# Eight least used experts as four fp32 pairs in the column halves of TensorE, interleaved with the all-token experts

## What was changed

The three all-token experts stay, and the five most used of the others keep the path above ("large"). The eight least used become four pairs. In a pair each expert has up to 64 tokens and one half of the array's columns (and of the PSUM partitions); the raw float32 weights go straight from the load into a full-precision float32 matmul, with no hi and lo parts. A pair has 12 chunk pairs (two loads of 512 KB, four matmuls of 512 columns) in a ring of three slots, and four chunk pairs are put behind each of the 12 steps of the all-token experts. The token's weight now goes into the hidden values of the all-token experts (a row `wrow`, one more VectorE multiplication per step), so that all experts accumulate in the same PSUM banks, and the three additions to `x` fall away. SyncE's order of loads mixes steps, chunk pairs and the first six chunks of the large experts.

```diff
+NL, NP = 5, 4
...
+PAIR_CHUNKS = 12
+PC = PAIR_CHUNKS * NP
+NSLOT = 3
...
# SyncE
+            def pair_load(c):
+                p, part, slot = c // PAIR_CHUNKS, c % PAIR_CHUNKS, c % NSLOT
...
+                if c >= NSLOT:
+                    hold(sp, p_used, PC * l + c - NSLOT + 1)
+                elif c:
+                    hold(sp, gat_psum, UNITS * (l + 1))
+                for e in range(2):
+                    dst = ring[2 * slot + e][:]
+                    if part < 8:
+                        sp.dma_start(dst.rearrange("p (k f) -> p k f", k=2), half_of("e_up" if part < 4 else "e_gate", at_p[e], part % 4)).then_inc(p_in[slot], 16)
+                    else:
+                        sp.dma_start(dst, rows_of(at_p[e], part - 8)).then_inc(p_in[slot], 16)
...
+                for u in range(2):
+                    for m in range(3):
+                        dense_load(u, m)
+                for c in range(NSLOT):
+                    pair_load(c)
+                for u in range(STEPS_D):
+                    step_ahead(u + 2, 0)
+                    for c in range(4 * u + NSLOT, min(4 * u + NSLOT + 4, PC)):
+                        pair_load(c)
+                        if c == 4 * u + NSLOT:
+                            step_ahead(u + 2, 1)
+                        if c == 4 * u + NSLOT + 2:
+                            step_ahead(u + 2, 2)
...
# VectorE
-                def add(e):
-                    dve.wait_ge(used[2], 2 * (t0 + TURNS_E * e + TURNS_E) + 1)
-                    for t in range(NT):
-                        last = nc.vector.scalar_tensor_tensor(out=x[:, t], in0=acc[:, t * D:(t + 1) * D], scalar=wr[:, t * NE + e:t * NE + e + 1],
-                                                              in1=x[:, t], op0=ALU.mult, op1=ALU.add)
...
+                def dense_hidden(u):
+                    n_, j = 2 * t0 + u, u % 2
+                    dve.wait_ge(silu_ready, n_ + 1)
+                    TTop(uw[:], PS[:, 4 + j, S:2 * S], wrow[:, u // (2 * TURNS_E)], ALU.mult).then_inc(gu_scaled, 1)
+                    dve.wait_ge(gu_scaled, n_ + 1)
+                    TTop(h32[:, j], gs[:, j], uw[:], ALU.mult)
...
# TensorE
-                gate_up(t0, 0)
-                for u in range(2 * TURNS_E * ND - 1):
-                    step(t0 + u // 2, u % 2, (ND + 1) * l + 1 + u // (2 * TURNS_E) if u % (2 * TURNS_E) == 0 else None)
+                def pair_chunk(p, c):
+                    at_c = PAIR_CHUNKS * p + c
+                    slot = at_c % NSLOT
+                    pe.wait_ge(p_in[slot], 32 * (PC // NSLOT * l + at_c // NSLOT + 1))
+                    if c == 0 and p:
+                        pe.wait_ge(eo_lo, NB * l + p)
+                    if c == 8:
+                        pe.wait_ge(eT_hi, NB * l + p + 1)
+                    for k in range(2):
+                        for e in range(2):
+                            rows, cs = slice(HALF * e, HALF * e + HALF), slice(k * 512, (k + 1) * 512)
+                            if c < 8:
+                                kk_, c0 = 2 * (c % 4) + k, P * (p % 2) + HALF * e
+                                last = mm(PS[rows, 6 + c // 4, :], xgp[p // 2][:, kk_, c0:c0 + HALF], ring[2 * slot + e][:, cs], start=(kk_ == 0), stop=(kk_ == KB - 1),
+                                          skip_group_check=True)
+                            else:
+                                c0 = (c - 8) * P + HALF * e
+                                last = mm(PS[rows, 6 + k, :], hTp[:, c0:c0 + HALF], ring[2 * slot + e][:, cs], start=(c == 8), stop=(c == 11), skip_group_check=True)
+                    last.then_inc(p_used, 1)
...
+                for p in range(NP):
+                    for s in range(3):
+                        u = 3 * p + s
+                        gate_up_half(t0 + u // 2, u % 2, 0)
+                        if s == 2:
+                            pair_turn(p)
+                        gate_up_half(t0 + u // 2, u % 2, 1)
+                        if u:
+                            down(t0 + (u - 1) // 2, (u - 1) % 2, u == 1)
+                        if s == 0 and p:
+                            pair_scatter(p - 1)
+                        for c in range(4 * s, 4 * s + 4):
+                            pair_chunk(p, c)
                 pe.wait_ge(hT_ready, 2 * t_end + 1)
                 up_or_gate(0, UB, 0, 2)
                 down(t_end - 1, 1)
-                for i in range(NR + 1):
+                for i in range(NL + 1):
...
```

More of the change, by code:

```diff
@@ L65 @@
 ND = 3
[L66 to L78, removed]
+NL, NP = 5, 4
+CAPS = tuple(-(-(TOP * S // rank) // 4) * 4 for rank in range(ND + 1, ND + NL + 1))
+SLOT_AT = tuple(sum(CAPS[:i]) for i in range(NL + 1))
+LARGE = SLOT_AT[NL]
+SLOTS = LARGE + P * NP
+HALF = P // 2
+assert TOP * S // (ND + NL + 1) <= HALF and NE == ND + NL + 2 * NP
+NB = NL + NP
+ROWS = CAPS + (P,) * NP
+BLOCK_AT = SLOT_AT + tuple(LARGE + P * (p + 1) for p in range(NP))
+UNITS = KB * 4
+STEPS_D = 2 * TURNS_E * ND
+PAIR_CHUNKS = 12
+PC = PAIR_CHUNKS * NP
+NSLOT = 3
 UNIT_BANKS = (0, 1, 2, 3, 5, 6)
-TURN_BANKS = (0, 1, 2, 3, 5, 6, 7)
-NC = 12 * NR
-PICKED = (4, 8, NR)
+TURN_BANKS = (0, 1, 2, 3, 5)
+NC = 12 * NL
+PICKED = (NL, NL + 2, NB)
 NRAW, NW = 6, 5
@@ L210, in both_blocks @@
         pickT = at("pickT", [P, NB, S], F32R, offset=RA_at + 4 * 2048)
-        xgh = at("xgh", [P, KB, SLOTS], F32R, offset=proj_at)
-        xgl = at("xgl", [P, KB, SLOTS], F32R, offset=RB_at)
+        xgh = at("xgh", [P, KB, LARGE], F32R, offset=proj_at)
+        xgl = at("xgl", [P, KB, LARGE], F32R, offset=RB_at)
+        pairs_at = (proj_at + 4 * KB * LARGE, RB_at + 4 * KB * LARGE)
+        xgp = [at(f"xgp{n}", [P, KB, 2 * P], F32, offset=pairs_at[n]) for n in range(2)]
+        wrow = at("wrow", [P, ND, S], F32, offset=pairs_at[0] + 4 * KB * 2 * P)
+        ring = [at(f"ring{n}", [P, 1024], F32, offset=o) for n, o in enumerate((
+            pairs_at[1] + 4 * KB * 2 * P, RA_at + 4 * (2048 + NB * S), tl_at, tl_at + 4 * 1024, xn_at, xn_at + 4 * 1024))]
+        poh = at("poh", [P, 1024], F32R, offset=gain_at)
+        pol = at("pol", [P, 1024], F32R, offset=gain_at + 4 * 1024)
+        uw = sb("uw", [P, S])
         w3h = at("w3h", [P, 1024], F32R, offset=tl_at)
@@ L443, in both_blocks @@
         gat_lo = sem("gat_lo")
-        e_in = [sem(f"e_in{n}") for n in range(NRAW)]
         e_hi = sem("e_hi")
@@ L455, in both_blocks @@
         y_done = sem("y_done")
+        wrow_ready = sem("wrow_ready")
+        p_in = [sem(f"p_in{n}") for n in range(NSLOT)]
+        p_used = sem("p_used")
         def chunk_raw(q, k, width):
@@ L645, in _, with chosen @@
                 hold(sp, eid_ready, l + 1)
[L646 to L654, removed]
+                def chosen(r):
+                    return ds(sp.value_load(eid_i[0:1, r:r + 1], min_val=0, max_val=NE - 1), 1)
@@ new lines, in half_of, with rows_of, dense_load @@
+                def half_of(name, at_e, c):
+                    return w[name][at_e].rearrange("o (k p) f -> p (o k) f", p=P)[:, 2 * c:2 * c + 2, :]
+                def rows_of(at_e, c):
+                    return w["e_down"][at_e, c * P:(c + 1) * P, :].rearrange("o f n -> f (o n)")
+                at_d = [None]
+                at_p = [None, None]
+                def dense_load(u, m):
+                    if u % (2 * TURNS_E) == 0 and m == 0:
+                        at_d[0] = chosen(u // (2 * TURNS_E))
+                    cols = slice(u % (2 * TURNS_E) * P, (u % (2 * TURNS_E) + 1) * P)
+                    if m < 2:
+                        src = w[("e_gate", "e_up")[m]][at_d[0]].rearrange("o (k p) f -> p (o k) f", p=P)[:, :, cols]
+                    else:
+                        src = w["e_down"][at_d[0], cols, :].rearrange("o f n -> f (o n)")
+                    step_load(m, t0 + u // 2, u % 2, src)
@@ L656, in _, with large_load @@
                 n = 0
-                def expert_load(src, rows):
+                at_l = [None, None]
+                def large_load():
                     nonlocal n
+                    if n < 8:
+                        i, part = 0, n
+                    elif n < NC - 4:
+                        i, part = (n - 8) // 12 + 1, (n - 8) % 12
+                    else:
+                        i, part = NL, n - NC + 12
+                    if part == 0:
+                        at_l[i % 2] = chosen(ND + i)
@@ L663, in expert_load, with step_ahead @@
                         hold(sp, e_lo, NC * l + n - NRAW + 1)
-                    dst = e_raw(n) if rows == 1 else e_raw(n).rearrange("p (k f) -> p k f", k=rows)
-                    sp.dma_start(dst, src).then_inc(e_in[n % NRAW], 16)
-                    n += 1
-                at_e = [None, None]
-                for i in range(NR + 1):
[L670 to L678, removed]
+                    if part < 8:
+                        sp.dma_start(e_raw(n).rearrange("p (k f) -> p k f", k=2), half_of("e_up" if part < 4 else "e_gate", at_l[i % 2], part % 4))\
```

(203 more changed lines are left out.)

111 lines of the change are left out of this document (62 added, 49 removed).

## What the kernel has to compute

```python
# shapes: x (1, 256, 1024), e_gate and e_up (16, 1024, 512), e_down (16, 512, 1024)
for layer in range(2):
    ...
    x = layer_norm(ALPHA * x + grouped_moe(x, router_w, router_bias, e_gate, e_up, e_down), ln3_g, ln3_b)
# grouped_moe: the router picks TOP_K = 2 of 16 experts for each token, with a weight each;
# the result is sum over the picked e of weight * (silu(x @ e_gate[e]) * (x @ e_up[e])) @ e_down[e]
```

## The kernel as it stood

| | |
|---|---|
| median of three runs | 2511.55 us |
| profiled execution, its own time (its span) | 2513.8 us |
| PE (matmul) busy | 2387.4 us, 95% |
| PEld (weight load) busy | 1989.4 us, 79% |
| DVE (VectorE) busy | 1661.4 us, 66% |
| ACT (ScalarE) busy | 1177.3 us, 47% |
| HBM read | 451.56 MB, 180 GB/s over the span |

### One profiled run, no edit

One profiled execution on the slowest core, in us unless ns is written; L12 is line 12 of the kernel. 1 busy time (PEld: TensorE's weight loads), 2 busy tenths in 40 slices (PEclk: granted clock), 3 DMA queues, 4 the chain that ended last, 5 costly groups with the idle time before them and its releaser, 6 DMA issues.

```text
span 2513.8 us, 38733 instructions
## 1 busy us (share of the span) xinstructions
PE 2387.4 (95%) x14259; PEld 1989.4 (79%) x14306; DVE 1661.4 (66%) x2097; ACT 1177.3 (47%) x1449; POOL 101.6 (4%) x82
## 2 busy tenths in 40 slices
PE   9999999999999999999999989999999999999997
PEld 8998887999899878799876768986555776986554
DVE  5666766666666676666652566668888457668887
ACT  5554423443655542344432344447765442447674
POOL 0000041000000014000000000000000000000000
PEclk9999999999999999999999999999999999999999
DMA  6667403566566730356563424569996532569995
GB/s 200 186 180 234 129 1 93 161 188 190 153 192 200 223 99 1 101 175 186 184 192 101 151 92 143 162 202 321 329 335 241 170 124 76 168 214 313 325 339 214
DMA packets 386970, 458.11 MB, mean 182 GB/s; under 512 B 18542, under 2 KB 273170, under 8 KB 386706
## 3 DMA queue, kind: packets, MB, share of 16 engines
q1 hardware_dynamic: 381824, 446.35, 55.8%
q10 hardware_dynamic: 5010, 9.98, 1.3%
HBM read 451.56 MB, written 1.05 MB: 180 GB/s over the span
## 4 chain that ended last, share of the span: by engine, by line
PE 51%; issue 36%; DVE 8%; ACT 2%; POOL 2%; DMA 0%; SPq 0%; DVEq 0%; ACTq 0%; POOLq 0%; PEldq 0%
PE PS L2121 4%; PE PS L2123 4%; PE PS L2122 4%; PE PS L2010 3%; PE PS L2012 3%; PE PS L2011 3%; PE PS L2222 2%; PE PS L2027 2%; PE PS L2224 2%; PE PS L2223 2%; PE PS L2028 2%; PE PS L2029 2%; PE PS L2141 1%; PE PS L2516 1%; PE PS L2486 1%
## 5 line engine op out<-in xcount | busy, mean ns | idle before, releaser
L1211 DVE TENSOR_TENSOR wlo<-raw,whi 128x1024 fp32r<-128x1024 f32 x336 | 409.8, 1223 | 294.5 <-ACT whi L754 291.5
L754 ACT ACTIVATE whi<-raw 128x1024 fp32r<-128x1024 f32 x336 | 353.7, 1055 | 355.8 <-PE PS L2012 289.9
L2010 PE MATMUL PS<-xTh,whi 128*128 128x256 f32 x1792 | 508.2, 284 | 5.9 <-DVE xTl L1178 3.9
L2011 PE MATMUL PS<-xTl,whi 128*128 128x256 f32 x1792 | 507.0, 283 | 0.0
L2012 PE MATMUL PS<-xTh,wlo 128*128 128x256 f32 x1792 | 507.0, 283 | 0.0
L2010 PEld LDWEIGHTS PS<-xTh,whi 128*128 128x128 f32 x1792 | 343.5, 192 | 12.2 <-DVE xTl L1178 4.9
L2011 PEld LDWEIGHTS PS<-xTl,whi 128*128 128x128 f32 x1792 | 343.5, 192 | 4.0
L2012 PEld LDWEIGHTS PS<-xTh,wlo 128*128 128x128 f32 x1792 | 343.5, 192 | 0.0
L1846 DVE TENSOR_TENSOR wlo<-raw,whi 128x1024 fp32r<-128x1024 f32 x188 | 221.6, 1220 | 25.6 <-ACT whi L801 25.6
L801 ACT ACTIVATE whi<-raw 128x1024 fp32r<-128x1024 f32 x188 | 190.5, 1052 | 32.4 <-DMA raw<-in_l_e_down_dram 11.7
L2222 PE MATMUL PS<-whi,xTh 128*128 128x416 f32 (+2 forms) x480 | 181.4, 378 | 15.2 <-DVE xTl L1178 5.0
(11 more groups left out here) (492 smaller groups left out, 4497.1 us busy)
## 6 DMA issues: line engine op xcount, KB each, us to landing
raw<-in_l_e_gate_dram SPq DMA_DIRECT2D x128, 512.0 KB, 5.3
raw<-in_l_e_up_dram SPq DMA_DIRECT2D x128, 512.0 KB, 5.9
raw<-in_l_e_down_dram SPq DMA_DIRECT2D x128, 512.0 KB, 4.7
raw<-in_ffn_w_gate_dram SPq DMA_DIRECT2D x88, 512.0 KB, 5.4
raw<-in_ffn_w_up_dram SPq DMA_DIRECT2D x88, 512.0 KB, 6.3
raw<-in_ffn_w_down_dram SPq DMA_DIRECT2D x88, 512.0 KB, 3.4
raw<-in_w_in_dram SPq DMA_DIRECT2D x64, 416.0 KB, 4.1
raw<-in_l_xkv_dram SPq DMA_DIRECT2D x32, 512.0 KB, 3.8
```

The source lines that it names most:

```text
L754: nc.scalar.activation(whi[:, m if slot is None else slot], raw[:, m, j], ACT.Copy).then_inc(hi_done[m], 1)
L1211: nc.vector.tensor_tensor(wlo[:, w], raw[:, m, j], whi[:, w].bitcast(F32), ALU.subtract).then_inc(lo_done[m], 1)
L2010: mm(out_, whi[:, m, ks], xTh[:, k, :], start=(k == 0), stop=False)
L2011: mm(out_, whi[:, m, ks], xTl[:, k, :], start=False, stop=False)
```

## Expected

Loads were taken to bound the new stretch: per layer -151 + (207 - 107) = -51 us, less about 8 us of extras, gives -43 us, twice -86 us. Expected were 2425 us, range 2395 to 2475, with 0.91 for faster.

## Measured

Change in run time: -1.4%.

| | before | after |
|---|---|---|
| median | 2514.59 us (4 runs, 2510.96 to 2521.43) | 2478.97 us (4 runs, 2475.42 to 2483.01) |
| profiled execution (span) | 2513.8 us | 2478.8 us |
| PE busy | 2387.4 us | 2305.3 us |
| DVE busy | 1661.4 us | 1417.0 us |
| ACT busy | 1177.3 us | 981.0 us |

The changed kernel is faster by 1.45%: the ratio is 0.9855, with a 95% interval of 0.9829 to 0.9881. Forecast were 86 us less; it is 36 us less, and the time lies just above the forecast range.

The account below looks back on a forecast made before the run.

Parts of the forecast that it names:

- what is taken away: Picked-token stretch: removing eight experts at 18.9 us each was to save 151 us per layer.
- the chunk pair: Behind the all-token steps: with no overlap of the two halves, one takes 1.75 us and four take 7.0 us.
- the row that the 438 ns came from: Profile row before the change: 64 starts from 1339.6 to 1367.2 us, read as one fp32 matmul of 512 columns each.
- The danger named in the forecast: New stretch: column-half matmuls at twice 438 ns make a step 22 us, the stretch 267 us, time about 2540 us; slower: 0.06.
- the loads' time taken for the time of a step: New stretch: 5.8 MB per step needs 17 to 17.7 us of DMA against 15.3 us on TensorE, so loads set it.
- exposed landings: New stretch, ring of three: some 8 us added per layer to 12 x 17.4 = 209 us of loads.
- the 207 forecast: New stretch per layer: 209 us of loads, less some 10 us loaded ahead, plus some 8 us for exposed landings.
- the steps before: All-token steps of the kernel before the change: put at about 107 us per layer, bound by TensorE.
- gather, weight row and scatters: Additional gather, weight row and scatters between steps: about 8 us per layer off the gain.
- the 43 forecast: Net gain per layer: -151 + (207 - 107) = -51 us, less about 8 us, so -43 us.
- what could not set the time: Splitting work on VectorE and ScalarE: it falls too, but sets nothing here; no size given.

## Review

### Why the forecast was right in its direction and too large in its gain

**The main cause.** The change takes 150 us a layer out of the part that six matmuls and one load for each weight chunk had bound, and puts the same weights behind the all-token steps. There a step needs 16.3 us of TensorE, and its loads can come in 17.0 us or less. The change pays 131 us a layer for that, not some 100, mostly because loads and matmuls of a step do not overlap as they could: the ring holds three chunk pairs and four are used in one piece, so the fourth load is issued only when the first chunk pair has ended, and TensorE waits 1.6 to 3.9 us for it in every step, 26.4 and 27.2 us in the two layers. With two of a step's four chunk pairs moved ahead of the down product (in two pieces), and nothing else changed, these waits fell to 4.3 and 2.0 us, the steps grew by 105 and 102 us, and the kernel took 2421.85 instead of 2478.97 us. That the three slots are too few for four uses in one piece was tested by moving uses and by taking a slot away (2629.41 us with two); a ring of four slots, or another order of issue on SyncE, was not tried.

**Right: what is taken away.** Eight experts at 18.9 us each, 151 us a layer, were forecast to leave the picked-token part. Measured were 150.1 us (260.3 to 110.1) and 150.7 us (261.9 to 111.2).

**Right by luck, through two errors: the chunk pair.** It was forecast at 1.75 us, from a matmul of 438 ns and no overlap of the halves; chunk pairs in a row start every 1.72 us. But the row that the 438 ns came from counts records, and an fp32 matmul leaves two, 429 ns apart: one of 512 columns takes 858 ns. The two halves run side by side, their records 6 to 7 ns apart in start, so four matmuls take the time of two. With both experts put into one half a chunk pair took 3.43 us, a step 22.95 us and the kernel 2569.77 us. The Trainium skill bears on both the single matmul and the overlap: "FP8 and Floating Point Precision", under "TensorE Precision Notes", has true FP32 as four passes through the array, and "TensorEngine Tiling (Array Packing)", under "Key Properties", has different tiles working in parallel. This trace agrees: 858 ns at 2.4 GHz are 2059 cycles, four for each of 512 columns, and 1.72 against 3.43 us for the same four matmuls in two halves and in one. The danger named in the forecast, a matmul in a half at twice 438 ns, was thus true for the single matmul, and did not slow the kernel because the two overlap. (The time named with it, about 2540 us, comes to some 2545 by the forecast's own terms.)

**Wrong: the loads' time taken for the time of a step.** This is the step that failed. The forecast said that loads set the new stretch (the all-token steps with the chunk pairs behind them), at 17.4 us a step, with 8 us a layer for exposed landings. It took the larger of TensorE's and DMA's time, as if both ran all the time. Measured were 19.2 and 19.3 us a step at a DMA share of 0.84 and 0.83: loads were late in each step and idle in another part of it. Against the 8 us for exposed landings, the waits alone are 26.4 and 27.2 us. The sum closes: 195.8 us of matmuls (what the stretch took with half of the pairs' bytes, less its waits) + 26.4 us of waits + half of 17.1 us at 1.2 GHz = 230.8 us, against 230.0 measured; in the second layer it gives 232.2 against 231.7.

With the chunk pairs in two pieces the stretches took 204.0 and 201.4 us, against the 207 forecast, and the time was 2421.85 us, against 2425. That the forecast fits this kernel is in part luck: loads did not set its steps either. TensorE waited for them only 4.3 and 2.0 us there, and half of the pairs' bytes made the stretch hardly shorter (202.3 and 201.6 us). What set it was TensorE's 16.3 us a step, which the forecast had at 15.3 us with the scatter left out.

**Wrong: the clock was left out.** Behind five or six of the twelve waits a layer (waits of 1.9 to 3.9 us) the granted clock fell to 0.5 (1.2 GHz), for 17.1 and 18.5 us in all. By the sum above this lost about 9 us a layer. With the chunk pairs in two pieces, and waits of 4.3 us in one layer and 2.0 in the other, one interval of 3.4 us was left in each; with half of the pairs' bytes, and waits of at most 1.6 us, none. With a ring of two slots, and two waits of about 3.6 and 2.7 us a step, 81.9 and 100.2 us of the two stretches were at 1.2 GHz, and the kernel took 2629.41 us.

**Mis-sized: the steps before.** They were put at 107 us; from the first gate matmul to the first picked-token matmul they took 99.3 us. So of the 31 us a layer by which the steps grew more than forecast (131 against 100), 8 are this and 23 to 25 the new stretch (230 and 232 us against 207). On the other side, the 8 us a layer set aside for gather, weight row and scatters were too much: the gather part costs the first layer at most 4.2 us (its first gate matmul starts at 1581.5 instead of 1577.3 us) and the second nothing (from the first layer's last scatter to the second's first gate matmul it is 201.2 us instead of 202.6), and the scatters between steps are in the 195.8 us. In all, 8 + 24 us too little and some 7 us too much make the 25 us a layer between the 43 forecast and the 18 measured.

**Right: what could not set the time.** VectorE and ScalarE lost 244 and 196 us of work, and in the first layer's new stretch VectorE is busy 68 of 230 us. No wait of TensorE there was for them but one of 0.7 us.

### What to carry to other kernels

When loads and matmuls of a loop both come near its length, the larger of the two is a lower bound, not a forecast: look where in the loop the buffers come free. A ring whose slots are all used in one piece is filled again only after that piece has begun; here four uses in one piece of a ring of three cost 57 us, low clock included, and moving two of them, without more memory, gave that back. Check the count of a row against the program's loops before a spacing is read off it.

### What was not expected of the hardware

- An fp32 matmul of 512 columns shows as two records 429 ns apart and takes 858 ns; two such matmuls in the two column halves take 858 ns together, with records 6 to 7 ns apart in start.
- A change between full-width fp32r matmuls and half-width fp32 ones took about 0.09 us each way: in the changed kernel the start-to-start time was 0.32 us instead of 0.23 going in, and 0.52 instead of 0.43 coming out. In two pieces there are 11 or 12 more such pairs of changes a layer, about 2 us; with that, 195.8 + 4.3 of waits + 1.7 for the clock + 2.0 = 203.8 us stand against the 204.0 measured.
- DMA moved up to 440 GB/s in slices of 0.4 us when several loads were queued, though whole windows of 20 us showed at most 363 GB/s before.
- Short repeated waits cost more than themselves: with two a step (3.6 and 2.7 us on average, ring of two slots) the clock was at 1.2 GHz for 81.9 of 303.5 us, with one a step (2.2 us, the changed kernel) for 17.1 of 230.0 us.
